# The two channel sums of a layer norm as a pair of 64-column matmuls in one PSUM bank

## The edit

The ones matrix gives 64 equal output rows instead of 128. The sum goes into rows 0 to 63 of one bank and the sum of squares into rows 64 to 127 of the same bank, so a norm claims one bank instead of two. VectorE reads each half twice, once for the upper and once for the lower 64 rows of its result, so that mean and variance stand on all 128 rows as before: its chain has five operations instead of three. The bank is handed back behind the last of them.

```diff
     def sums(l, which, t):
         bank.rotate("sum", l, which, t)
-        bank.rotate("sq", l, which, t)
...
         def ln_sums(l, which, t):
             n = TN[t]
             claim("sum", l, which, t)
-            claim("sq", l, which, t)
             for c in range(8):
                 e.wait_ge(*at("ys", l, which, t, c))
                 ys = YS2[:, c, 0:n] if which == 2 else g1v(t, c)
-                e.matmul(ps("sum", l, which, t)[:, 0:n], lhsT=ONES[:, :], rhs=HM[:, c, tok(t)], start=(c == 0), stop=(c == 7))
-                mm = e.matmul(ps("sq", l, which, t)[:, 0:n], lhsT=ONES[:, :], rhs=ys, start=(c == 0), stop=(c == 7))
-            mm.then_inc(*sig("pe_out", ("psg", "sum", l, which, t), ("psg", "sq", l, which, t)))
+                out = ps("sum", l, which, t)
+                e.matmul(out[0:64, 0:n], lhsT=ONES[:, 0:64], rhs=HM[:, c, tok(t)], start=(c == 0), stop=(c == 7))
+                mm = e.matmul(out[64:128, 0:n], lhsT=ONES[:, 0:64], rhs=ys, start=(c == 0), stop=(c == 7))
+            mm.then_inc(*sig("pe_out", ("psg", "sum", l, which, t)))
...
             e.wait_ge(*at("psg", "sum", l, which, t))
-            e.tensor_scalar_mul(out=mean, in0=ps("sum", l, which, t)[:, 0:n], scalar1=1.0 / D).then_inc(
-                *sig("dve_out", ("mean", l, which, t), ("psg_read", "sum", l, which, t)))
+            both_sums = ps("sum", l, which, t)
+            for r in (0, 64):
+                e.tensor_scalar_mul(out=mean[r:r + 64, :], in0=both_sums[0:64, 0:n], scalar1=1.0 / D).then_inc(
+                    *sig("dve_out", ("mean", l, which, t)))
             e.wait_ge(*at("mean", l, which, t))
             e.tensor_tensor(out=sq, in0=mean, in1=mean, op=ALU.mult).then_inc(*sig("dve_out", ("mean_sq", l, which, t)))
             e.wait_ge(*at("mean_sq", l, which, t))
-            e.scalar_tensor_tensor(out=var, in0=ps("sq", l, which, t)[:, 0:n], scalar=1.0 / D, in1=sq, op0=ALU.mult,
-                                   op1=ALU.subtract).then_inc(
-                *sig("dve_out", ("var", l, which, t), ("psg_read", "sq", l, which, t)))
+            for r in (0, 64):
+                e.scalar_tensor_tensor(out=var[r:r + 64, :], in0=both_sums[64:128, 0:n], scalar=1.0 / D, in1=sq[r:r + 64, :],
+                                       op0=ALU.mult, op1=ALU.subtract).then_inc(
+                    *sig("dve_out", ("var", l, which, t), ("psg_read", "sum", l, which, t)))
```

More of the change, by code:

```diff
@@ L817, in ybys @@
                 ts = full_tiles(l)
-                e.wait_ge(*at("psg", "sq", l, 2, ts[ts.index(t) - 1]))
+                e.wait_ge(*at("psg", "sum", l, 2, ts[ts.index(t) - 1]))
             ys = YS2[:, c, 0:n] if which == 2 else g1v(t, c)
@@ L1311, in gpsimd_program @@
             affine(l, 1, tiles[nt - 2])
-            e.wait_ge(*at("psg", "sq", l, 1, tiles[-1]))
+            e.wait_ge(*at("psg", "sum", l, 1, tiles[-1]))
             load_w1(1)
```

## What the kernel has to compute

```python
def _layer_norm(x, g, b):
    xf = x.astype(jnp.float32)
    mu = jnp.mean(xf, axis=-1, keepdims=True)
    var = jnp.mean(jnp.square(xf - mu), axis=-1, keepdims=True)
    return ((xf - mu) * lax.rsqrt(var + LN_EPS)).astype(x.dtype) * g + b

def _layer(x, cond, attend, ...):
    ...
    mix = (jax.nn.sigmoid(ga) * attn + jax.nn.sigmoid(gc) * conv) @ w_o
    x = _layer_norm(ALPHA * x + g1 * mix, ln1_g, ln1_b)
    h = x * (1 + sc2) + sh2
    f = jnp.square(jax.nn.relu(h @ w1 + b1)) @ w2 + b2
    x = _layer_norm(ALPHA * x + g2 * f, ln2_g, ln2_b)
    return x, k, v
```

## The kernel as it stood

| what | value |
|---|---|
| three timed runs | 4119.02, 4227.03 and 3870.65 us (median 4119.02) |
| the profiled execution's own time | 3868.25 us |
| its span, slowest core (core 6) | 3866.5 us |
| spans of the eight cores | 3837.2 to 3866.5 us |
| TensorE matmul busy | 3563.5 us (92%) |
| VectorE busy | 1929.1 us (50%) |
| ScalarE busy | 1579.0 us (41%) |
| GpSimd busy | 490.2 us (13%) |

### One profiled run, no edit

The page is one execution under the profiler, slowest core; times in us unless marked ns, Lnnn a source line. Parts: engine busy times, 40 slices in busy tenths (PEclk is TensorE's granted clock), DMA queues, the critical chain, the costliest instruction groups (busy, mean ns, idle before and its releaser), DMA issues.

```text
span 3866.5 us, 62691 instructions; the slowest of 8 cores (3837.2 to 3866.5 us)
## 1 busy us (share of the span) xinstructions
PE 3563.5 (92%) x21392; PEld 1779.3 (46%) x21392; DVE 1929.1 (50%) x3252; ACT 1579.0 (41%) x2594; POOL 490.2 (13%) x612
## 2 busy tenths in 40 slices
PE   4889997999989899899998999899998999989995
PEld 1433554555544355355544345445554335435553
DVE  2134647444562464744463455564445346474447
ACT  1575126111476812611156842531147761351123
POOL 1000004100020000311111000121012000030003
PEclk9999998999999999999999999999999999999998
DMA  9765322754245344285317443085535444142201
GB/s 216 162 128 113 64 41 35 113 78 68 34 146 130 75 105 70 38 125 85 58 42 219 108 104 61 12 119 82 80 44 175 124 123 80 24 66 44 44 1 77
DMA packets 220337, 339.62 MB, mean 88 GB/s; under 512 B 10112, under 2 KB 184192, under 8 KB 215424
## 3 DMA queue, kind: packets, MB, share of 16 engines
q0 software_dynamic: 178560, 178.80, 31.5%
q1 hardware_dynamic: 41472, 156.81, 12.4%
HBM read 455.64 MB, written 58.72 MB: 133 GB/s over the span
## 4 chain that ended last, share of the span: by engine, by line
PE 77%; DVE 8%; DMA 5%; issue 5%; ACT 4%; DVEq 0%; POOL 0%; ACTq 0%; SPq 0%; POOLq 0%
PE PS L474 68%; PE PS L576 4%; DVE X L1138 3%; PE PS L551 3%; DMA X<-mtab 2%; DMA kT_out<-SCR 2%; DVE X L1104 2%; DVE X L1141 1%; DMA RG<-w_in 1%; PE PS L489 1%; PE PS L637 1%; PE PS L638 1%; ACT HM L820 1%; DVE PT L1149 1%; DVE SCR L1116 1%
## 5 line engine op out<-in xcount | busy, mean ns | idle before, releaser
L474 PE MATMUL PS<-HM,RG 128*128 128x512 bf16 (+4 forms) x6624 | 1342.8, 352 | 104.1 <-DVE SCR L1116 49.4
L474 PEld LDWEIGHTS PS<-HM,RG 128*128 128x128 bf16 x6624 | 624.9, 99 | 721.2 <-issue 227.0
L847 ACT ACTIVATE ZB<-PT 128x512 bf16<-128x512 bf16 (+2 forms) x544 | 305.7, 562 | 1023.2 <-DVE PT L1149 1020.7
L1104 DVE SCALAR_TENSOR_TENSOR X<-PS,DER,X 128x512 f32<-128x512 f32 (+2 forms) x680 | 449.7, 667 | 462.6 <-PE PS L474 461.9
L1149 DVE TENSOR_SCALAR PT<-PS,CST 128x512 bf16<-128x512 f32 (+2 forms) x544 | 362.8, 667 | 368.8 <-PE PS L474 365.9
L474 PE MATMUL PS<-ZB,GK 128*128 128x512 bf16 (+2 forms) x2176 | 407.8, 347 | 5.8 <-DVE PT L1149 3.5
L807 ACT ACTIVATE PT<-PS 128x512 bf16<-128x512 f32 (+1 forms) x272 | 144.5, 531 | 540.9 <-PE PS L474 520.0
L474 PE MATMUL PS<-ZB,RG 128*128 128x512 bf16 (+2 forms) x1632 | 327.1, 347 | 0.0
L474 PEld LDWEIGHTS PS<-ZB,GK 128*128 128x128 bf16 x2176 | 209.0, 98 | 193.9 <-issue 11.3
L789 ACT ACTIVATE GK<-PS 128x1024 bf16<-128x1024 f32 (+2 forms) x248 | 234.3, 967 | 76.3 <-PE PS L551 75.4
L820 ACT ACTIVATE HM<-X 128x512 bf16<-128x512 f32 (+2 forms) x272 | 150.3, 553 | 244.7 <-PE PS L474 113.5
(11 more groups left out here) (116 smaller groups left out, 3558.0 us busy)
## 6 DMA issues: line engine op xcount, KB each, us to landing
X<-mtab SPq DMA_DIRECT2D x128, 448.0 KB, 4.5
RG<-w_in POOLq DMA_DIRECT2D x72, 512.0 KB, 12.6
SCR<-w_mod POOLq DMA_DIRECT2D x54, 512.0 KB, 7.5
RG<-w POOLq DMA_DIRECT2D x48, 512.0 KB, 7.7
GK<-w POOLq DMA_DIRECT2D x48, 512.0 KB, 16.9
xs<-X SPq DMA_DIRECT2D x9, 2048.0 KB, 8.0
X<-xs SPq DMA_DIRECT2D x9, 2048.0 KB, 20.5
QB<-w POOLq DMA_DIRECT2D x32, 512.0 KB, 12.0
```

The lines of the kernel that those rows point to most:

```text
L474: mm = e.matmul(ps(*name)[:, 0:n], lhsT=lhs(w, kc), rhs=rhs(w, kc), start=(kc == 0), stop=(kc == nk - 1))
L847: e.activation(out=HID[k % 2][:, fc, 0:TN[t]], in_=pt("w1", l, g, t, fc)[:, 0:TN[t]], func=AF.Square).then_inc(*sig("act_out", ("ff", l, g ...
L1104: e.scalar_tensor_tensor(out=xt(t)[:, oc, :], in0=ps(*name)[:, 0:TN[t]], scalar=der(kind, t, oc), in1=xt(t)[:, oc, :], op0=ALU.mult, op1=A ...
```

## Timing with the edit

The kernel needs nearly the same time, 0.48% more.

The changed kernel is slower: its time is 1.0048 times that of the kernel before, with a 95% interval of [1.0029, 1.0066], about 19 us. Its profiled execution took 3889.71 us. The spans of its eight cores were 3853.3 to 3887.9 us, against 3837.2 to 3866.5 us; a single core can go either way (core 6 fell from 3866.5 to 3853.3 us), but the fastest and the slowest both rose.

What follows compares the result with a forecast made beforehand. TensorE was taken to bound the kernel mostly, VectorE the output projection. Per layer, 6 us gained less 3 to 4 us added: net some 3 us, 12 us in all, giving 3856 us, range 3832 to 3892 us.

Steps and rivals of the forecast that it cites:

- That 64-column pairs run side by side, and what that is worth: Norm sums on TensorE: paired matmuls give back some 1.6 us per 512-token norm, counted at about four norms, 6 us a layer.
- That VectorE's extra time would count only at two to three norms a layer, all in the output projection: Output projection, where VectorE paces: 1.4 us added at two to three norms, 3 to 4 us a layer.
- The price of one norm: VectorE's chain: one more mean at 0.68 us and one more variance at 0.69 us, 1.4 us a norm at 512 tokens.
- The bank that is held to the chain's end: Bank of sums: free about 3.6 us after the chain's start instead of 0.7 and 2.3, but wanted one group later; unpriced.
- The strongest way to the other side: VectorE's chain on the path at all 34 norms, shorter sums turning wholly into waits: some 43 us added, 3910 us.

## Looking back

### Why the forecast of a small gain was wrong

The main cause of the measured outcome: VectorE's two extra operations per norm, 39.8 us more VectorE work in all, lie almost wholly on the path. With them taken away, and the pairs and the single bank kept (a kernel without the subtraction of the mean), the time fell from 1.0048 to 0.9944 of the kernel before, about 40 us; and when two operations of that size were put back behind the chain, where neither the variance nor the bank waits for them, it rose to 1.0062. The kernel before with nothing but the two extra operations took 3893.62 and 3902.86 us, against 3856.2 to 3868.65 us without them.

A table by stage shows where. It is worked out from the start of each stage's first matmul, in us summed over the four layers, as the mean of the six cores whose traces hold every matmul, one profiled execution of each kernel. The last MLP runs to the end of the span, and the column of k, v and q holds the 46 to 47 us before the first of these products too. The gates, not shown, stay at 697.6 to 697.8 us. In the row with two operations behind the chain, cores 2 and 3 had a granted clock of 0.960 and 0.961; without them the two stages on the right read 435.3 and 638.8 us, and the two on the left are the same within 0.2 us.

| kernel | output projection | MLP | k, v and q | attention |
|---|---|---|---|---|
| before | 305.4 | 1789.8 | 427.3 | 631.2 |
| changed | 300.4 | 1798.2 | 435.3 | 637.1 |
| changed, three-operation chain | 292.3 | 1772.9 | 429.9 | 634.7 |
| changed, three operations and two behind | 301.7 | 1797.5 | 440.0 | 642.1 |
| changed, two banks a norm | 308.3 | 1800.1 | 427.3 | 626.1 |
| before, five-operation chain | 312.8 | 1810.7 | 426.7 | 631.2 |

- **That 64-column pairs run side by side, and what that is worth: right in its sum, in part by luck.** The forecast read from the attention's matmuls that a norm would give back some 1.6 us of TensorE time, and counted it at four of eight norms a layer, mostly in the MLP, 24 us in all. The pairs start 0.22 to 0.24 us apart, TensorE's busy time fell by 37.7 us where 45 were forecast, and the pairs and the single bank with a chain of three operations brought 22 us: 13.1 us in the output projection and 16.9 us in the MLP by the table, less 6.1 us in the two stages to their right. But the forecast gave the output projection nothing and the saved bank no price, and a good part came from there. The table's last two rows, both with five operations and two banks, differ in the pairs alone: these take 4.5 us off the output projection (312.8 to 308.3) and 10.6 us off the MLP (1810.7 to 1800.1). One bank instead of two, which gives the changed kernel, takes off another 7.9 us (308.3 to 300.4) and 1.9 us (1800.1 to 1798.2).
- **That VectorE's extra time would count only at two to three norms a layer, all in the output projection: wrong, and this is the step that failed.** It was priced at 3 to 4 us a layer, about 14 us in all; it cost about 40 us. (Set against 6 us a layer from the pairs that leaves 8 to 12 us of gain in all, of which the forecast took the upper end.) The forecast took the MLP to be TensorE's. But four or five norms a layer sit in the MLP, one at its start and the others at its end, where VectorE adds residuals, rectifies and scales with hardly a gap. The table puts 25.3 us of the difference between the changed kernel and that with three operations into the MLP (1798.2 less 1772.9) and 8.1 us into the output projection. Adding the five operations to the kernel before costs the MLP 20.9 us as well. The mean over the MLP hides this: in the windows of the second layer's MLP on core 5 (stretch and length, then busy time and instructions of PE, PEld, DVE, ACT and POOL, granted clock, DMA share and GB/s) VectorE of the changed kernel is busy for half of the whole, but for 21.45 of 22.60 us in a stretch around the norms at its end. The trace of the kernel before, the third row, had 20.91 of 23.00 us there:

```profile
1977.00:1999.60 22.60, 19.63 (x109) 9.43 (x107) 21.45 (x36) 15.13 (x28) 9.76 (x8) 1.00 0.22 94
1580.80:2008.50 427.70, 409.47 (x2496) 213.17 (x2497) 229.42 (x361) 133.94 (x237) 74.49 (x93) 0.98 0.50 79
...
1977.00:2000.00 23.00, 21.08 (x115) 10.74 (x113) 20.91 (x35) 16.17 (x30) 9.78 (x8) 1.00 0.22 92
```

- **The price of one norm: a little low.** The forecast said 1.4 us at 512 tokens. From the start of the chain to the next residual it was 2.20 us with three operations; with five it was 4.03 us, of which about 0.3 us is a middle operation that took longer in that instance (0.98 instead of 0.69 us). That leaves about 1.5 us.
- **The bank that is held to the chain's end: of little weight, as far as the runs resolve it.** The forecast said that it comes free later and is wanted a group later, and gave it no price. TensorE's waits that end at the chain rose from 76.4 to 132.0 us. With two banks instead of one they fell to 105.9 us, and the time stayed at 1.0034 [1.0022, 1.0047]. Freed earlier, TensorE waits for VectorE elsewhere: its waits for all of VectorE's operations were 160.1 us before, 208.0 us with one bank and 214.7 us with two (core 5). In the two stages with the norms the kernel with one bank was even the shorter, by 9.8 us.
- **The strongest way to the other side, with the chain on the path at every norm, was the right mechanism.** It gave 43 us for VectorE, close to the 40 us measured, but coupled it with no gain at all from the pairs. The two effects add up: 40 us lost less 22 us gained is close to the 19 us slower that was measured.

What stays open: the table's changed row is 17.4 us longer than that before, and only 3.4 us of it lie in the output projection and the MLP, where the 33.4 us of the two operations outweigh the 30.0 us from pairs and bank. Another 8.0 us lie in the k, v and q products, which hold one norm a layer from the second on, and 5.9 us in the attention, which holds none. In these two stages together the three kernels with one bank a norm are 6.1 to 15.6 us longer than that before (without the cores 2 and 3 named above), and the two with five operations and two banks are not (0.6 and 5.1 us shorter). So the other order in which banks are handed out may play a part there; but between cores of one kernel the first layer's attention alone has a standard deviation of 2.7 to 6.3 us, each row is one execution, and no run isolates it.

### What to carry to other kernels

Price a trade between two engines in the stretch where the work stands, not by the engine that is busiest over the span: here TensorE is busy 92% of it and VectorE 50%, and yet almost every added microsecond of VectorE counted, because norms come where VectorE works with hardly a gap. Narrow results are not cheap to widen: a VectorE operation on 64 rows takes as long as one on 128, so halving TensorE's columns doubled VectorE's reads of the sums, from two operations a norm to four. The Trainium skill, "TensorEngine Tiling (Array Packing)", section "PSUM Bottleneck", says that tiling speeds up TensorE but not the evacuation of PSUM; these runs agree, with TensorE's busy time 37.7 us shorter and VectorE's 39.8 us longer.

### What the runs showed of the hardware that was not expected

At the place looked at here TensorE starts at its lower clock level after a long wait, and in the changed kernel the norm's sums fall into it. In the second layer's output projection (core 5) of the changed kernel, TensorE stood still for 8.84 us, until VectorE's chain was done; its granted clock was 0.50 in the next 3.5 us and 0.52 from 1573.1 to 1575.4 us, the level of 1.2 GHz, and 1.00 from 1575.5 us on, that of 2.4 GHz. The pairs of the next norm begin 0.43 us apart and end 0.21 us apart (timeline):

```profile
1573.10 0.64 PE L636 MATMUL PS<-HM,ONES 128*64 128x512 bf16 x1
...
1573.53 0.63 PE L636 MATMUL PS<-HM,ONES 128*64 128x512 bf16 x1
...
1575.50 0.38 PE L636 MATMUL PS<-HM,ONES 128*64 128x512 bf16 x1
...
1575.71 0.38 PE L636 MATMUL PS<-HM,ONES 128*64 128x512 bf16 x1
```

So at this place five of the eight pairs cost twice what they do elsewhere. In the kernel before, the wait at the same place was 5.51 us, the granted clock 0.51 in the 5 us behind it, and the sums came after that at 1.00, 0.21 to 0.22 us apart:

```profile
1567.99 5.15 PE L474 MATMUL PS<-GK,QB 128*128 128x256 bf16 x24 [5.51 <-DVE SCR L1116]
1572.98 0.38 PE L637 MATMUL PS<-HM,ONES 128*128 128x512 bf16 x1
1573.20 0.38 PE L638 MATMUL PS<-GK,ONES 128*128 128x512 bf16 x1
```

The mean granted clock was 0.965 to 0.971 over the cores of the changed kernel and 0.971 to 0.975 over those of the kernel before, so the clock might seem to be the cause. The traces speak against it: TensorE was busy at the lower level for 129.5 us before and 121.0 us in the changed kernel (mean of the six cores of the table), and the kernel before with the five-operation chain had nearly the old clock, 0.969 to 0.974, and was still some 25 us or more slower. The stretches at the lower level did grow, from 210.3 to 249.7 us, but what grew in them is TensorE's waiting.
